# Input tokens fed as columns and normalised through ones matmuls, with a new order of the first loads, in a hybrid decoder layer on eight cores

## The edit

x comes from DRAM already laid out with channels on partitions (prepared on the host, as the reversed pre part and the other inputs are), in three blocks of main tokens (414, 320 and 336) and three of pre tokens (352, 344 and 344). A block is loaded as four chunks of four channel groups each, into eight slots. ScalarE squares a chunk, TensorE multiplies it with a matrix of 1/128 (four matmuls a chunk, 16 to a block), so that the mean square stands on every partition; ScalarE forms the root by Ln and Exp, and VectorE multiplies x, the gain and the root in one instruction for each channel group. The transposes, their copies and the roots on GpSimd are gone. The first weight slab is issued after the second chunk has been squared, no longer at the start; the second block of x is asked for once the first chunk of the first block is scaled; slabs 1, 2 and 3 follow the squaring of chunk 5 and the scaling of chunks 6 and 7. The six f units of gp = 0 wait chunk by chunk.

```diff
--- before.py
+++ after.py
@@ -49,6 +49,7 @@
     nc = bass.Bass("TRN2", target_bir_lowering=False)
     dt = nc.dram_tensor
     xall = dt("xall", [2110, D], F32, kind="ExternalInput").ap()
+    xT_d = dt("xT", [128, 16 * 2110], F32, kind="ExternalInput").ap()
     xsT_d = dt("xsT", [128, 256], F32, kind="ExternalInput").ap()
     sh = dt("sh", [16, 8, 128, 128], F32, kind="ExternalInput").ap()
     sc = dt("sc", [16, 30, 1024], F32, kind="ExternalInput").ap()
...
@@ -171,9 +171,10 @@
         Tst = [T(50124 + i * 256, 256).rearrange("p (m v) -> p m v", v=128) for i in range(4)]
         S0_ = [T(51148 + i * 1024, 1024) for i in range(2)]
 
-        xin = [T(a, 2048) for a in (43452, 45500, 47548, 19336, 21384)]
-        xsq = T(51644, 1024).bitcast(BF)
-        xnb = [T(49596 + i * 1024, 1024).bitcast(BF) for i in range(2)]
+
+        xslot = [45936 + i * 1656 for i in range(4)] + [20376, 21784, 27592, 29640]
+        xsq_ = [T(a, 828).bitcast(BF) for a in (43452, 44280, 45108, 39204)]
+        xr_ = [T(38052, 414), T(38466, 414)]
 
 
         U4_ = [T(a, 2104).bitcast(BF).rearrange("p (s t) -> p s t", t=1052) for a in (15176, 39880)]
@@ -219,26 +220,30 @@
 
         ptiles = [(i * 128, 128) for i in range(8)] + [(1024, 16)]
         mtiles = [(i * 128, 128) for i in range(8)] + [(1024, 46)]
-        xtiles = [(1040 + t0, n) for t0, n in mtiles] + [(t0, n) for t0, n in ptiles]
         pblocks = [(0, 352), (352, 344), (696, 344)]
         MB = [(30, 384, 0), (414, 320, 384), (734, 336, 704)]
         CBL = [(0, 358), (358, 356), (714, 356)]
 
-        def xdst(i):
-            return (xT3, mtiles[i][0]) if i < 9 else (xTp3, ptiles[i - 9][0])
-
-        def xbuf(i):
-
-            if i < 9:
-                return i % 5, i - 5 if i >= 5 else None
-            return (i - 9) % 3, i - 4 if i < 12 else i - 3
+
+        xblocks = [(xT3, 0, 414), (xT3, 414, 320), (xT3, 734, 336)] + [(xTp3, c0, n) for c0, n in pblocks]
+        XSLOT = [0, 1, 2, 3, 4, 5, 6, 7, 0, 1, 2, 3] + [4, 5, 0, 1, 2, 3] * 2
+        XSQ = [c % 4 for c in range(12)] + [c % 3 for c in range(12, 24)]
+
+        def user_of(table, c):
+
+            old = [i for i in range(c) if table[i] == table[c]]
+            return old[-1] if old else None
+
+        def xchunk(c):
+            n = xblocks[c // 4][2]
+            return T(xslot[XSLOT[c]], 4 * n).rearrange("p (k t) -> p k t", t=n)
 
         def mix(c):
             return mixA[:, c, :] if c < 8 else mixB[:, c - 8, :]
 
 
         d_vec, d_id, d_cst = sig("d_vec"), sig("d_id"), sig("d_cst")
-        d_x = [sig("d_x%d" % i) for i in range(5)]
+        d_x = [sig("d_x%d" % i) for i in range(8)]
         d_wb = [sig("d_wb%d" % i) for i in range(4)]
         d_S0 = [sig("d_S0%d" % i) for i in range(2)]
         d_Sn = [sig("d_Sn%d" % i) for i in range(2)]
...
@@ -281,13 +286,17 @@
             return UN[gp].index(unit)
 
 
-        X_AT = {0: (0, 1, 2, 3), 1: (4,), 2: (5,), 3: (6,), 4: (7, 8)}
-        X_AT.update({u: (9 + i,) for i, u in enumerate((12, 14, 16, 18, 19, 21, 22, 24, 25))})
-        XS_AT = {0: (("sq", 2), ("sc", 1), ("sq", 3), ("sc", 3), ("sq", 4)), 1: (("sq", 5), ("sc", 5), ("sq", 6)),
-                 2: (("sq", 7),), 3: (("sc", 7), ("sq", 8)),
-                 8: (("sq", 9),), 10: (("sq", 10), ("sc", 9)), 12: (("sq", 11),), 14: (("sq", 12), ("sc", 11)),
-                 16: (("sq", 13),), 18: (("sq", 14), ("sc", 13)), 19: (("sq", 15),), 21: (("sq", 16), ("sc", 15)),
-                 22: (("sq", 17),), 24: (("sc", 17),)}
+
+        XO_AT = {0: 0, 9: 3, 16: 4, 22: 5}
+        XO_IN = {0: 1, 2: 2}
+        XS_AT = {0: (("sq", 0), ("sq", 1), ("sq", 2), ("sq", 3), ("rt", 0), ("sq", 4), ("sq", 5), ("sq", 6), ("sq", 7),
+                     ("rt", 1)),
+                 2: (("sq", 8), ("sq", 9), ("sq", 10), ("sq", 11), ("rt", 2)),
+                 6: (("sq", 12), ("sq", 13)), 8: (("sq", 14), ("sq", 15)), 10: (("rt", 3),),
+                 11: (("sq", 16), ("sq", 17)), 15: (("sq", 18), ("sq", 19)), 16: (("rt", 4),),
+                 18: (("sq", 20), ("sq", 21)), 21: (("sq", 22), ("sq", 23)), 22: (("rt", 5),)}
+        XN_AT = {0: tuple(range(12)), 10: (12,), 12: (13,), 13: (14,), 14: (15,), 17: (16,), 19: (17,), 20: (18,),
+                 22: (19,), 23: (20,), 24: (21,), 25: (22,), 26: (23,)}
 
 
         PRE_AT = [[] for _ in range(4 * NU)]
@@ -342,22 +351,17 @@
 
 
         def pe(e):
-            def x_tile(i):
-                n = xtiles[i][1]
-                xb = xnb[i % 2]
-                e.wait_ge(v_c.s, v_c.at("identb"))
-                if i % 2 == 0:
-                    e.wait_ge(v_x.s, v_x.at("xn", i))
-                else:
-                    e.wait_ge(a_x.s, a_x.at("xn", i))
-                for hf in range(2):
-                    p3 = psb(4 + hf).rearrange("p (k t) -> p k t", t=128)
-                    if i:
-                        e.wait_ge(v_x.s, v_x.at("xT", i - 1, hf))
-                    for k in range(8):
-                        ins = e.transpose(out=p3[:, k, 0:n], in_=xb[0:n, (hf * 8 + k) * 128:(hf * 8 + k + 1) * 128],
-                                          identity=identb[0:n, 0:n])
-                    ins.then_inc(p_x.on(i, hf), 1)
+            def x_ones(b):
+
+                n = xblocks[b][2]
+                if b >= 2:
+                    e.wait_ge(a_x.s, a_x.at("ln", b - 2))
+                for c in range(4 * b, 4 * b + 4):
+                    e.wait_ge(a_x.s, a_x.at("sq", c))
+                    for k in range(4):
+                        ins = e.matmul(ps(4 + b % 2)[:, 0:n], onesb, xsq_[XSQ[c]][:, k * n:(k + 1) * n],
+                                       start=(c % 4 == 0 and k == 0), stop=(c % 4 == 3 and k == 3))
+                    ins.then_inc(p_x.on(c), 1)
 
             def pre_step(gp, kind, m, part=0):
                 if kind == "t":
@@ -472,19 +476,29 @@
                                    start=(k == 0), stop=(k == 15))
                 return ins
 
+            def first_unit(u, b, m, bi):
+
+                c0, n, _ = MB[bi]
+                for c in range(4 * bi, 4 * bi + 4):
+                    if c % 4 == 3 and u in XO_IN:
+                        x_ones(XO_IN[u])
+                    e.wait_ge(v_x.s, v_x.at(c))
+                    for k in range(c % 4 * 4, c % 4 * 4 + 4):
+                        ins = e.matmul(ps(b)[:, 0:n], wb[0][:, k, m * 128:(m + 1) * 128], xT3[:, k, c0:c0 + n],
+                                       start=(k == 0), stop=(k == 15))
+                return ins
+
+            e.wait_ge(v_c.s, v_c.at("identb"))
             for gp in range(4):
                 for u, (kind, m, bi) in enumerate(UN[gp]):
                     un = gp * NU + u
                     b = un % 3
-                    for i in (X_AT.get(u, ()) if gp == 0 else ()):
-                        x_tile(i)
+                    if gp == 0 and u in XO_AT:
+                        x_ones(XO_AT[u])
                     w = {"pf": 0, "of": 0, "pv": 1, "ov": 1, "q": 2, "g": 3}[kind]
                     e.wait_ge(d_wb[w].s, d_wb[w].at(gp))
                     if gp == 0:
-
-                        last = {"of": (3, 5, 8), "q": (8, 8, 8), "g": (8, 8, 8), "pf": (17, 17, 17)}.get(kind)
-                        last = last[bi] if last else min(bi + 1, 8) + (9 if kind == "pv" else 0)
-                        e.wait_ge(v_x.s, v_x.at("xT", last, 1))
+                        e.wait_ge(v_x.s, v_x.at(4 * bi if kind == "of" else 23 if kind[0] == "p" else 11))
                     if un >= 3:
                         e.wait_ge(a_blk.s, a_blk.at((un - 3) // NU, (un - 3) % NU))
                     if kind == "pv" or kind == "ov":
@@ -496,6 +510,8 @@
                     elif kind == "pf":
                         c0, n = pblocks[bi]
                         ins = feat(b, wb[0], m, xTp3, c0, n)
+                    elif gp == 0 and kind == "of":
+                        ins = first_unit(u, b, m, bi)
                     else:
                         c0, n, _ = MB[bi]
                         ins = feat(b, wb[w], m, xT3, c0, n)
@@ -789,23 +805,25 @@
             e.wait_ge(v_c.s, v_c.at("ct"))
             e.activation(out=ct, in_=ct, func=AF.Tanh, scale=0.5).then_inc(a_c.on("ct"), 1)
 
-            def x_sq(i):
-                n = xtiles[i][1]
-                b = xbuf(i)[0]
-                e.wait_ge(d_x[b].s, d_x[b].at(i))
-                if i:
-                    e.wait_ge(a_x.s, a_x.at("sq", i - 1))
-                e.activation(out=xsq[0:n, :], in_=xin[b][0:n, :], func=AF.Square, scale=D ** -0.5,
-                             accum_out=ssb[0:n, i:i + 1]).then_inc(a_x.on("sq", i), 1)
-
-            def x_sc(i):
-
-                n = xtiles[i][1]
-                e.wait_ge(g_x.s, g_x.at("rs", i))
-                if i >= 2:
-                    e.wait_ge(p_x.s, p_x.at(i - 2, 1))
-                e.activation(out=xnb[1][0:n, :], in_=xin[xbuf(i)[0]][0:n, :], func=AF.Copy,
```

(127 more changed lines are left out.)

## The program it belongs to

```python
def _rmsnorm(x, g):
    return x * lax.rsqrt(jnp.mean(x * x, axis=-1, keepdims=True) + EPS) * g

def _layer(h, conv_buf, S0, ...):
    z = _rmsnorm(h, g_mix) @ w_in                  # 2048 -> 6144 columns
    q, f, i, og, ga, gb = split(z)                 # 4 x 1024 for group A, 2 x 1024 for group B
    # group A: gated linear recurrence of 8 heads (128 x 128 state), in chunks of 64 tokens
    # group B: GLU, causal depthwise convolution of width 31, group norm, silu
    h = h + concat([o_a, o_b]) @ w_out
    h = h + (silu(_rmsnorm(h, g_ffn) @ w_gate) * (_rmsnorm(h, g_ffn) @ w_up)) @ w_down
```

## The kernel as it stood

| what | value |
|---|---|
| time, median of 3 runs | 1790.7 us (1786.55 to 1790.76) |
| the profiled execution: time, and span of its slowest core | 1786.13 us, 1784.5 us |
| spans of the eight cores | 1775.9 to 1784.5 us |
| mean granted TensorE clock | 0.980 to 0.986 |
| TensorE (PE) busy | 1683.4 us, 94% |
| VectorE (DVE), ScalarE (ACT), GpSimd (POOL) busy | 485.8, 481.2, 196.8 us |
| PE busy in 0 to 60 us, 60 to 90 us, 90 to 120 us | 24.95, 20.40, 24.59 us |
| PE busy in 120 to 150 us, 150 to 180 us | 27.39, 30.00 us |
| granted clock in 40:50, 50:60, 60:75, 75:90, 90:120, 120:150 us | 0.77, 0.84, 0.69, 0.88, 0.83, 1.00 |
| the 288 transposes of x (L358) in the page | 23.5 us busy |
| first matmul of a projection (L471) | at 31.6 us |

### Profiler output for the unedited kernel

How to read it: one execution, slowest core, us unless ns; L and a number is a source line. 1 busy time by engine, 2 the same in 40 slices (tenths; PEclk the granted TensorE clock), 3 DMA queues, 4 the chain that set the end, 5 groups by cost and what they waited for, 6 DMA issues and landing times.

```text
span 1784.5 us, 33883 instructions; the slowest of 8 cores (1775.9 to 1784.5 us)
## 1 busy us (share of the span) xinstructions
PE 1683.4 (94%) x13840; PEld 1192.6 (67%) x13840; DVE 485.8 (27%) x921; ACT 481.2 (27%) x895; POOL 196.8 (11%) x167
## 2 busy tenths in 40 slices
PE   3689999999998998999999999999999999999997
PEld 2457767667665564455666666666666679999986
DVE  3453454535544223343111111111111100000016
ACT  4552354544554545111101010101000001100103
POOL 2121011110131100000100101011010000000016
PEclk9789999999999999999999999999999999999999
DMA  9677254362588995634647466665865595555556
GB/s 237 125 180 99 45 95 75 72 101 45 95 171 151 165 174 104 197 131 72 89 54 95 58 85 77 82 88 71 111 81 78 72 224 72 66 66 66 71 85 192
DMA packets 257828, 188.25 MB, mean 105 GB/s; under 512 B 5243, under 2 KB 248443, under 8 KB 253359
## 3 DMA queue, kind: packets, MB, share of 16 engines
q0 software_dynamic: 193840, 102.77, 44.9%
q1 hardware_dynamic: 63837, 83.32, 15.7%
HBM read 254.20 MB, written 27.91 MB: 158 GB/s over the span
## 4 chain that ended last, share of the span: by engine, by line
PE 85%; ACT 4%; DVE 4%; DMA 3%; issue 3%; SPq 0%; DVEq 0%; ACTq 0%; POOL 0%; POOLq 0%
PE PS L471 51%; PE PS L778 16%; PE PS L705 6%; PE PS L494 5%; DMA arena<-xall 3%; PE PS L555 2%; PE PS L760 1%; DVE arena L1228 1%; ACT L837 1%; ACT arena L807 1%; ACT arena L798 0%; DVE arena L1242 0%; PE PS L358 0%; PE PS L677 0%; PE PS L721 0%
## 5 line engine op out<-in xcount | busy, mean ns | idle before, releaser
L471 PE MATMUL PS<-arena 128*128 128x344 bf16 (+6 forms) x6528 | 987.3, 312 | 8.3 <-DVE arena L1107 8.3
L471 PEld LDWEIGHTS PS<-arena 128*128 128x128 bf16 x6528 | 635.3, 98 | 337.8 <-issue 13.6
L778 PE MATMUL PS<-arena 128*128 128x256 bf16 x2816 | 310.2, 273 | 0.8 <-DVE arena L1495 0.8
L778 PEld LDWEIGHTS PS<-arena 128*128 128x128 bf16 x2816 | 275.6, 98 | 33.5 <-issue 1.2
L1495 DVE TENSOR_TENSOR arena<-PS,arena 128x352 bf16<-128x352 f32 (+1 forms) x132 | 68.5, 519 | 546.7 <-PE PS L471 546.7
L1036 ACT ACTIVATE arena<-PS 128x352 f32<-128x352 f32 (+1 forms) x132 | 60.8, 460 | 556.5 <-PE PS L471 556.5
L494 PE MATMUL PS<-arena 128*128 128x256 bf16 (+1 forms) x1152 | 141.7, 280 | 1.5 <-ACT arena L899 1.4
L494 PEld LDWEIGHTS PS<-arena 128*128 128x128 bf16 (+1 forms) x1152 | 110.7, 99 | 20.5 <-issue 2.1
L1668 POOL DMA_DIRECT2D arena<-w_gate x22 | 25.3, 1148 | 700.6 <-PE PS L471 516.5
L1058 ACT ACTIVATE arena<-arena 128x256 bf16<-128x256 f32 x64 | 26.6, 416 | 272.2 <-DVE arena L1534 272.2
L705 PE MATMUL PS<-arena 128*128 128x512 bf16 x448 | 99.9, 384 | 0.0
(11 more groups left out here) (192 smaller groups left out, 1049.7 us busy)
## 6 DMA issues: line engine op xcount, KB each, us to landing
arena<-w_in POOLq DMA_DIRECT2D x24, 1024.0 KB, 11.9
arena<-xall SPq DMA_DIRECT2D x24, 1024.0 KB, 9.5
arena<-w_gate POOLq DMA_DIRECT2D x22, 1024.0 KB, 10.1
arena<-w_up POOLq DMA_DIRECT2D x22, 1024.0 KB, 14.2
arena<-w_down POOLq DMA_DIRECT2D x7, 2816.0 KB, 22.2
arena<-arena SPq DMA_DIRECT2D x128, 65.8 KB, 3.6
arena<-sh SPq DMA_DIRECT2D x16, 512.0 KB, 5.0
shn<-arena SPq DMA_DIRECT2D x16, 512.0 KB, 5.9
```

What stands on the lines that cost most here:

```text
L471: ins = e.matmul(ps(b)[:, 0:n], w[:, k, m * 128:(m + 1) * 128], src3[:, k, c0:c0 + n], start=(k == 0), stop=(k == 15))
L778: ins = e.matmul(ps(j % 7)[:, 0:256], hm_[k][:, ti * 128:ti * 128 + 128], w[:, k, :], start=(k == 0), stop=(k == NFF - 1))
```

## Measured

Run time stayed within half a per cent, down by 0.33%.

The changed kernel takes 1782.54 us (median of 7 runs) against 1790.7 us for the kernel before in the same comparison. The ratio is 0.9967, 95% interval 0.9953 to 0.9981: faster by 0.33%, some 6 us, where 20 us were forecast. Seven of the eight cores reach the end of the first stage sooner; core 0, the slowest in the profile after, reaches it at 152.0 us and before at 147.9 us. That end is taken as the start of the first transposes of the pre part, 33 units into gp = 0.

What follows compares the result with a forecast made beforehand. TensorE was taken to be bound by x in the first 140 us; 9 (waits) + 9 (work) + 5 (clock) - 3 (new waits) = 20 us saved, giving 1770 us, range 1757 to 1785, faster at 0.87.

Steps and rivals of the forecast that it cites:

- Waits: First stage: with main x in at about 51 us, TensorE idles 44 us before it is dense, 8 to 9 us less.
- 3 us of new ones: Second half of x: squarings ahead of evictions in ScalarE's order and loads shared with slabs 2 and 3 cost 3 us.
- Landing: DMA queues: blocks two and three (17.5 us), slab 1 (8.7 us) and constants put main x's last token at about 51 us.
- dense from 58 us: TensorE, first stage: no more idling from 58 us, having done about 14 us of work by then.
- The second slab: Weight queue: slab 1, priced at 8.7 us of DMA, counted before the last token of main x at about 51 us.
- TensorE's work: 288 transposes (23.5 us busy) go, 96 ones matmuls near 0.15 us each (14.4 us) come: 9 us less.
- The granted clock: TensorE at 60 to 120 us: clock of 0.69 to 0.88 cost some 10 us; a denser start returns about 5 us.
- The rival to this: Extra-matmul run: pace inside waits hides behind landings, roots and products; end moves under 1.5 us, ratio 0.996 to 0.9975.
- Holding back the second block: Load of x: requesting block two behind the first scaled chunk costs its full 6 us, within the slower case.
- The forecast's way to a slower kernel (1798 us): ScalarE waits for late chunks before evictions, three times for 9 us or more, plus block two's 6 us; slower at 0.07.

## Looking back

### Why the gain was a third of the forecast

**What happened.** The change made the kernel 0.33% faster (ratio 0.9967, 0.9953 to 0.9981), about 6 us, and the forecast was 20 us. The direction was right and the size wrong: 1782.54 us lies near the slow end of the range given (1757 to 1785 us), and the gain is under half of what was forecast. The measured gain is TensorE's shorter waiting for x: as a mean of the eight cores the waits up to the end of the first stage fell from 48.9 to 42.0 us, and that stage ends at 148.0 in place of 154.2 us. What TensorE spent outside its waits did not fall (105.3 us before, 106.0 us after), and there the forecast had 14 of its 20 us. Of the 6.2 us 3.8 are still there at the last matmul of the down projection (1762.2 against 1766.0 us).

**Waits: forecast 9 us less, then 3 us of new ones; measured 6.9 us less.** This net is near, in part by luck, for it is made of other parts. The forecast had 44 us of waiting up to 58 us and set them against all 52.5 us of the slowest core before, of which 13.9 us lay behind its first i unit. On the slowest cores the waits up to the first i unit were 38.6 us before and 35.0 us after, and behind it 13.9 and 10.3 us (as means 37.3 and 33.5, 11.6 and 8.5 us). TensorE was said to have worked 14 us by then; it had spent 29 us outside its waits by 64 us. Landing came out as placed: the last chunk of main x was expected at about 51 us and landed at 51.2 us, against 55.9 us before. This too was partly luck, as the first slab landed at 28.4 and not at 23 us, and the second, counted ahead of the last chunk, only at 62.4 us. The step behind it failed: TensorE was said to be dense from 58 us, and the last product came at 63.8 us, as good as the 64.4 us before. The sixteen products of a block can't begin until its root is there at 56.0 us and then take 7.8 us in a row; the old tiles of 128 tokens had only 8.5 us behind their last landing, the block has 12.6 us. Meanwhile TensorE had done more of the f units, which left 20 matmuls at that time and not 32; this, and the shorter waits behind the first i unit, make the gain.

**The second slab was mis-timed too.** It was taken to land before main x, and landed at 62.4 us. It was priced at 8.7 us, from 2.57 MB read as 2.57 slabs (a slab is 1.05 MB, which makes 9.1 us), and took 25.3 us from issue to landing beside the loads of x; the first took 12.8 us. In a run whose products of x did not wait for the root, the f units ended at 57.1 us on the slowest core, and TensorE then stood 15.7 us for that slab (7.5 us or more on every core); the first i unit began no sooner (68.2 against 67.7 us as means of the cores). Removing the tail alone could not have given the early start that was forecast.

**TensorE's work: forecast 9 us less; measured none.** With the next one this is the step that failed and the main reason for the small gain: the ones matmuls cost as much as the transposes that they replaced. The 96 of them were priced at 0.15 us, 14.4 us in all. They were 24.2 us busy, as the 288 transposes had been (23.5 us). They stand behind waits for squares, and there TensorE mostly steps at its lower level: the matmuls of 414 columns came 0.345 us apart, 1.2 columns a ns, and four of 344 behind a wait of 3.27 us took 1.30 us, where four of 336 behind 1.15 us took 0.73 us. By the Trainium skill ("TensorE: Matmul & The Clock Gate", section "Back-to-back issue gap") the gap of isolated matmuls of N columns is N/1.2 ns while the array is cold and N/2.4 + 2.5 ns once it is warm; the 0.345 us of this trace, for 414 columns, are the first of the two to the digit. The price is what a matmul takes in a dense stretch (12 of 344 columns in 1.91 us), and it was used for ones that come in fours between waits.

**The granted clock: forecast 5 us back; measured none.** The denser start was to lift the clock from the 0.69 to 0.88 that the slowest core had from 60 to 120 us before. As a mean of the eight cores it was 0.79 from 60 to 90 us before and after, 0.93 and 0.95 from 90 to 120 us, and 0.99 and 0.985 from 120 to 150 us. The slowest core before, with 0.83 from 90 to 120 us, was the lowest of the eight there, so less was to be had than it showed. Waits and ones matmuls aside TensorE spent as long as before: 152.0 - 45.3 - 24.2 = 82.5 us on the slowest core, against 159.0 - 52.5 - 23.5 = 83.0 us before. The waits were shorter in sum, but on the slowest cores there were 21 of them and not 17; whether that held the clock down is not shown. That the rate was a part of what was missing is shown by the run that put extra matmuls of 128 columns into the waits: with nothing removed, the ones matmuls went from 24.2 to 17.4 us (still 3.0 us above their price), the granted clock of 50 to 100 us from 0.86 to 1.00, and the first stage ended 5.0 us sooner (143.0 us; ratio of the whole 0.995, 0.9932 to 0.9967). The same skill page (section "HAM oscillation — how this bites in real kernels") describes bursts of matmuls between waits for data that each begin at the lower rate; the two groups behind 3.25 and 3.27 us in this trace agree.

**The rival to this was that TensorE's pace hides in the waits, and only the path from landing to product counts.** It is part of the truth. In a run with a quarter of the ones matmuls (most channels left out of the mean square) the first stage ended only 4.3 us sooner though 16 us of busy time were gone: the mean waits rose by 7.9 us, and the matmuls of the f units that followed stepped at 0.247 in place of 0.20 us. And when the products no longer waited for the root, the stage ended 5.8 us sooner though the mean waits were nearly the same in sum (41.4 against 42.0 us): TensorE spent 100.8 in place of 106.0 us outside them. Work in a stage that waits for data can't be subtracted from the time at its price, in either direction.

**Holding back the second block: feared to cost 6 us, it pays.** The forecast's way to a slower kernel (1798 us) counted this hold as a loss. The opposite is so: without that hold the kernel took a ratio of 1.0086 (1.0055 to 1.0116), 1.2% more than with it. The first slab then landed near 43 us in place of 28.4 us, TensorE waited 22.6 us for it, and the first i unit came 6.9 us later. That is about half of the loss: on the cores that kept their usual clock (0.983 or more) the kernel was 4.5 us slower than the old one, so by an estimate some 10 us slower than with the hold, and the rest goes with a mean clock of 0.967 to 0.972 on 60 of 80 core spans. What the late issue of the first slab is worth was not resolved: with the slab at the start again the ratio was 0.9983 (0.9972 to 0.9993) with the first stage 1.0 us sooner, and the same delay alone in the old kernel gave 0.9984 (0.9945 to 1.0024) with the first stage 0.9 us later.

**What stays open.** The three gains of single causes (4.3, 5.8 and 5.0 us in the first stage, each from one profiled execution) were not tried together, so it isn't known whether they add up to the missing 14 us. In the times of the whole kernel their intervals overlap that of the changed kernel. Of the 6.2 us won in the first stage 2.4 are not there at the last matmul of the down projection; no run asked where they went.

### What to carry to other kernels

Price a matmul by where it will stand: in groups of four between waits it costs what the slow stretches of the old trace show (there 16 transposes took 1.86 us, later 1.05 us), and work taken out there comes back only in part (here 4.3 of 16 us). When a wait is to be shortened, list what lands or is scaled right behind it (here the second weight slab, which landed 1.4 us before the last product of main x was done) before counting the whole wait as won. And where two DMA queues share the engines, it can pay to protect the small, needed transfer by holding the large one back: here that hold brought the first slab 15 us sooner, and the kernel was 1.2% slower without it, about half of which was a lower clock.

### What was not expected of the hardware

- A granted clock of 1.00 in a stretch does not mean that its matmuls ran at the upper level. From 0 to 20 us the changed kernel reads 1.00, while its ones matmuls of 414 columns stepped at 0.345 us, 1.2 GHz; the kernel before reads 1.00 from 20 to 30 us, with 16 transposes in 1.86 us that later took 1.05 us.
- A low clock lasted long. With block two asked for at once the slowest core had a granted clock of 0.81 up to 160 us and still 0.93 from 160 to 440 us, where the changed kernel has 0.99, with less waiting of TensorE. Between two points of the work, from the end of the first stage (161.1 us) to the last transpose of the pre part (439.6 us), that core took 278.5 us and waited 6.7 us, and the changed kernel's slowest core took 267.8 us and waited 10.6 us. Mean granted clocks of six cores were 0.967 to 0.971, of the other two 0.983 and 0.989. Of these, the core at 0.989 had waited as long for the first slab (22.9 us), read 1.00 from 100 us on, and had a span of 1777.6 in place of 1804.7 us, so the late slab alone does not bring the low clock. The kernel before shows it too, on 12 of 136 core spans. Why it comes and stays is not settled by these runs.
- The first slab was delayed much by x in the other queue: it took 28.4 us from issue to landing with the second block of x asked for at once, and 12.8 us when that block was held. By the Trainium skill ("DMA: Bandwidth & Descriptors", section "Issuing engines are not separate DMA queues") transfers of different engines' queues run on the same 16 DMA engines and interleave; the trace agrees.
